# Eight matmuls of a row of zeros in each step of the attention of two layers

## The chip, the cores and the metric

The kernel runs as one program on 1 core of one Trainium2 chip. The metric is the time of one execution on the device in microseconds (us), lower is better. Six engines are named in the profile: PE is TensorE's matmul stream and PEld its weight loads, DVE is VectorE, ACT is ScalarE, POOL is GpSimd, SP is SyncE, which starts the transfers of the weights.

## The reference

The reference computes six transformer layers for 256 tokens of 1024 features, one after the other. Each layer is a feed-forward block, a mixer and a second feed-forward block, all with a residual and a root-mean-square norm. The mixers of the six layers are a gated linear recurrence, a neighbourhood attention (`na`), a latent attention (`mla`), the recurrence again, and twice a mixer of four branches. The change touches the attention of `na` and of `mla` alone. Both have 16 heads; cut to what matters they are

```python
# na: 256 tokens as 4 rows of 64; every window reaches all 4 rows
s = jnp.einsum('bqhd,brkhd->bhqrk', q_r, k_blk).astype(jnp.float32) * scale
s = jnp.where(col_mask[:, None, :], s + bias, NEG_INF)
p = jax.nn.softmax(s.reshape(B, NA_HEADS, GRID_W, win_r * GRID_W), axis=-1)
return jnp.einsum('bhqrk,brkhd->bqhd', p, v_blk)

# mla: dense, q and k have 64 + 32 features, v has 64
s = jnp.einsum('bqhd,bkhd->bhqk', q_b, k).astype(jnp.float32) * scale
p = jax.nn.softmax(s, axis=-1).astype(v.dtype)
return jnp.einsum('bhqk,bkhd->bqhd', p, v)
```

## The kernel before

Activations lie with features on the partitions, as tiles of 128 features by 256 tokens. Weights come as slabs of 1 MB from HBM into three buffers (`raw`), ScalarE rounds each into a high part (`high`, L1047) and VectorE forms the low part (`low`, L1458). A product of weights and activations is three matmuls (`three`, L423 to L425). The order of the work on every engine is written out by hand, engine by engine, and semaphores tie the engines together. Each engine takes its instructions in that order.

The attention of `na` and `mla` is software-pipelined over pairs of heads. TensorE's part is `attention` (L594): a loop of `pairs + 3` = 11 steps for the 8 pairs of 16 heads. In step i TensorE does, in this order,

- the scores of pair i into the banks `acc` (L610; `na` has one term of 64 features, `mla` a term of 64 and one of 32), for i below 8; from i = 2 on it waits first until ScalarE has taken the scores of pair i-2 out of the same banks (`exp_done`);
- the outputs of pair i-3 (L621), from i = 3 on, after a wait for the turned shares of that pair (`pt_ready`), and from pair 2 on for the bank of the pair two before it to be free (`ot_ready`);
- the transposes of the shares of pair i-2 (L629) into the banks `prod`, for i from 2 to 9, with a wait for the shares of each of the two heads (`p_ready`).

VectorE in its own step i adds the bias (L1655, in `na` alone), takes the maxima of pair i (L1656), and scales the exponentials of pair i-1 to shares (L1661 and L1663, which gives `p_ready`); from step 4 on it ends with the low part of an output pair (`low_out`, L1680, which gives `ot_ready`). ScalarE in its step i copies the turned shares of pair i-2 out of `prod` (L1123, which gives `pt_ready`) and takes the exponentials of pair i (L1128), alternating over the two heads: copy, exponentials, copy, exponentials; then it copies out the high part of an output pair (L1133).

The row of zeros, `zero16`, is one partition of 512 elements in bf16, set to zero at the start. The kernel already uses it: `zero` (L450) clears a bank by a matmul of one row and 512 columns. In other places matmuls of few rows are used as well; `spread` (L774), which sends one row for each of 8 heads to the head's features, has 8 rows.

The attention of the last two layers (inside `branches`) has code of its own and isn't touched.

Of the kernel before, what the change touches and what calls it, by code (L numbers as in the profile page):

```python
# [15 lines left out]
P = 128  # L16
T = 256
# [119 lines left out]
def build(nc, W, PRM, CST, START, RPB, XIN, OUT, TOE_ROWS, TOE):  # L137
    ctx = ExitStack()
    with ctx:
        def sb(name, shape, dt=F32):  # L140
            return ctx.enter_context(nc.sbuf_tensor(name, shape, dt))
# [33 lines left out]
        zero16 = sb("zero16", [1, 4 * P], BF16)  # L175
# [4 lines left out]
        prod = [ctx.enter_context(nc.psum_tensor(f"prod{i}", [P, 2, T], F32)) for i in range(2)]  # L180
# [113 lines left out]
        def half64(h):  # L294
            return slice(64 * (h % 2), 64 * (h % 2) + 64)
# [116 lines left out]
        def _(pe):  # L412
# [181 lines left out]
            def attention(kind, heads, scores, values):  # L594

                probs, probsT = buffers[kind]
                pairs = heads // 2
                pe.wait_ge(evac, n_prod[0])
                exps = c.now(exp_done)
                c.up(exp_done, heads)  # L600
                for i in range(pairs + 3):
                    if i < pairs:
                        if i >= 2:
                            pe.wait_ge(exp_done, exps + 2 * (i - 1))
                        terms = len(scores(2 * i, 0))
                        for tt in range(TT):
                            for n in range(terms):
                                for u in range(2):
                                    lhs, rhs = scores(2 * i + u, tt)[n]
                                    last = nc.tensor.matmul(acc[2 * (i % 2) + u][:, tt, :], lhs, rhs, start=(n == 0),  # L610
                                                            stop=(n == terms - 1))
                                    if tt == TT - 1 and n == terms - 1:
                                        last.then_inc(s_done, 1)
                    if i >= 3:
                        pair = i - 3
                        if pair >= 2:
                            pe.wait_ge(ot_ready, ot_base + pair - 1)
                        pe.wait_ge(pt_ready, c.up(pt_ready, 2))
                        for kt in range(TT):
                            for u in range(2):  # L620
                                last = nc.tensor.matmul(stat[pair % 2][half64(u), 0, :], values(2 * pair + u, kt), probsT[u][:, kt, :],  # L621
                                                        start=(kt == 0), stop=(kt == TT - 1))
                        last.then_inc(pv_done, 1)
                    if 2 <= i < pairs + 2:
                        for u in range(2):
                            pe.wait_ge(p_ready, c.up(p_ready))
                            for kt in range(TT):
                                for tt in range(TT):
                                    last = nc.tensor.transpose(prod[u][:, kt, tt * P:(tt + 1) * P],  # L629
                                                               probs[(2 * (i - 2) + u) % 4][:, tt, kt * P:(kt + 1) * P], ident)  # L630
                            last.then_inc(t_done, 1)
# [150 lines left out]
            def na(s):  # L782
# [3 lines left out]
                for j in range(2, 5):  # L786
# [20 lines left out]
                value_part(out, s + 11, 1)  # L807
                pe.wait_ge(norm_ready, c.up(norm_ready, 8))
                attention("na", NA_HEADS,
                          lambda h, tt: [(na_q[half64(h), h // 2, tt * P:(tt + 1) * P], na_k[half64(h), h // 2, :])],  # L810
                          lambda h, kt: na_v[:, kt, h * NA_DIM:(h + 1) * NA_DIM])
# [3 lines left out]
            def mla(s):  # L815
# [56 lines left out]
                for r in range(4):  # L872
                    lengths(r, ml_sqr[:, r, :])
                    if r == 0:
                        for pair in range(2):
                            rotate([ml_qr[:, 2 * pair + i, :] for i in range(2)])
                pe.wait_ge(norm_ready, c.up(norm_ready))
                attention("mla", MLA_HEADS,
                          lambda h, tt: [(ml_qn[half64(h), h // 2, tt * P:(tt + 1) * P], ml_kn[half64(h), h // 2, :]),
                                         (ml_qr[part32(h), h // 4, tt * P:(tt + 1) * P], ml_kr[part32(h), h // 4, :])],  # L880
# [1586 lines left out]
```

## Time and profile before

| | |
|---|---|
| time, median of 3 runs | 3631.4 us (3626.14 to 3635.76) |
| the profiled execution's own time | 3632.14 us |
| span of the profiled execution, first to last instruction | 3629.2 us |
| TensorE (PE) busy | 3498.6 us, 96% of the span |
| VectorE (DVE) busy | 2472.0 us, 68% |
| ScalarE (ACT) busy | 1521.3 us, 42% |
| mean granted TensorE clock | 0.976 |

A granted clock of 1.00 is TensorE's full 2.4 GHz, 0.50 is 1.2 GHz; a value between belongs to a stretch that saw both. In a timeline each row gives the start, the length, engine, line, operation, the tiles written and read, rows by columns of the weights, the shape that streams through, how many instructions are merged into the row, and in square brackets how long the engine was idle before and who released it. Consecutive matmuls overlap, so the distance from one start to the next tells what a group costs, not its length. A matmul in fp32 is two instructions in these counts, one in bf16 is one.

### The profile page before, as it was taken

To read this page: it belongs to the slowest core of one execution; us is meant where nothing else is said; L and a number is where in the kernel's file an instruction comes from. 1 tells how busy PE (TensorE), PEld (TensorE's weight loads), DVE (VectorE), ACT (ScalarE), POOL (GpSimd) and SP (SyncE) were. 2 spreads that over 40 slices of the span, in tenths; PEclk is the share of its full clock that TensorE was granted. 3 is DMA by queue.
4 is the path that set the end of the run, shared out by engine and by line. 5 is a ranking of instruction groups with operands and counts; after the bars stand their busy time and mean duration, and the time that the engine had idled before them with its cause. 6 is when DMAs were issued, how large, how long until landed. Compare 5 with 4: busy or idle time off the path is not lost.

```text
span 3629.2 us, 66212 instructions
## 1 busy us (share of the span) xinstructions
PE 3498.6 (96%) x27769; PEld 3373.8 (93%) x27769; DVE 2472.0 (68%) x2726; ACT 1521.3 (42%) x1510; POOL 189.8 (5%) x148
## 2 busy tenths in 40 slices
PE   8999999998899997799999999999999999999999
PEld 8998899997799997499999989999998999999899
DVE  7668667664766667666766866666777666677766
ACT  4354334342534343443435433433544343354433
POOL 0000011000000000000000000000241000024100
PEclk9999999999999998799999999999999999998999
DMA  6543374543254543035555325455434545543354
GB/s 249 178 177 121 114 222 176 192 176 133 78 195 166 194 170 131 35 140 187 183 185 178 124 94 188 171 195 187 174 129 151 190 168 197 185 174 128 141 196 162
DMA packets 98920, 593.00 MB, mean 163 GB/s; under 512 B 25684, under 2 KB 26836, under 8 KB 27736
## 3 DMA queue, kind: packets, MB, share of 16 engines
q1 hardware_dynamic: 97280, 586.71, 45.5%
q10 hardware_dynamic: 1496, 4.20, 0.3%
q8 instruction: 110, 1.80, 0.2%
q14 instruction: 34, 0.28, 0.0%
HBM read 588.77 MB, written 2.11 MB: 163 GB/s over the span
## 4 chain that ended last, share of the span: by engine, by line
PE 86%; DVE 7%; ACT 3%; issue 2%; DMA 1%; SPq 0%; DVEq 0%; ACTq 0%
PE prod L423 20%; PE prod L424 20%; PE prod L425 20%; PE acc L425 7%; PE acc L423 7%; PE acc L424 7%; DVE low L1458 2%; ACT high L1047 2%; DVE work L1732 1%; PE acc L610 1%; PE acc L914 1%; PE stat L764 0%; DMA work<-start 0%; PE stat L621 0%; PE acc L681 0%
## 5 line engine op out<-in xcount | busy, mean ns | idle before, releaser
L423 PE MATMUL prod<-xh,high 128*128 128x256 f32 x5840 | 1666.1, 285 | 31.1 <-DVE low L1473 13.0
L424 PE MATMUL prod<-xl,high 128*128 128x256 f32 x5840 | 1652.5, 283 | 0.0
L425 PE MATMUL prod<-xh,low 128*128 128x256 f32 x5840 | 1651.8, 283 | 0.0
L1458 DVE TENSOR_TENSOR low<-raw,high 128x2048 fp32r<-128x2048 f32 x537 | 1239.7, 2309 | 560.5 <-ACT high L1047 554.8
L1047 ACT ACTIVATE high<-raw 128x2048 fp32r<-128x2048 f32 x550 | 1049.0, 1910 | 1033.1 <-PE prod L425 575.9
L423 PEld LDWEIGHTS prod<-xh,high 128*128 128x128 f32 x5840 | 1109.0, 190 | 51.0 <-issue 27.5
L424 PEld LDWEIGHTS prod<-xl,high 128*128 128x128 f32 x5840 | 1109.0, 190 | 0.7
L425 PEld LDWEIGHTS prod<-xh,low 128*128 128x128 f32 x5840 | 1108.6, 190 | 0.0
L425 PE MATMUL acc<-ends,low 128*128 128x256 f32 x2112 | 594.8, 282 | 0.0
L423 PE MATMUL acc<-ends,high 128*128 128x256 f32 x2112 | 594.7, 282 | 0.0
L424 PE MATMUL acc<-ends,high 128*128 128x256 f32 x2112 | 594.6, 282 | 0.0
L423 PEld LDWEIGHTS acc<-ends,high 128*128 128x128 f32 x2112 | 397.7, 188 | 0.0
L425 PEld LDWEIGHTS acc<-ends,low 128*128 128x128 f32 x2112 | 397.6, 188 | 0.0
L424 PEld LDWEIGHTS acc<-ends,high 128*128 128x128 f32 x2112 | 397.6, 188 | 0.0
L1104 ACT ACTIVATE sg<-gs 128x512 f32<-128x512 f32 x120 | 75.9, 632 | 553.0 <-DVE gs L1607 553.0
L1607 DVE TENSOR_TENSOR gs<-prod,rstd 128x512 f32<-128x512 f32 x120 | 82.9, 690 | 153.4 <-PE prod L425 153.4
L423 PE MATMUL prod<-ends,high 128*128 128x256 f32 x512 | 152.9, 299 | 17.7 <-DVE work L2065 15.6
L1573 DVE TENSOR_TENSOR sg<-sg,gs 128x512 f32<-128x512 f32 x132 | 93.9, 712 | 92.9 <-ACT sg L1104 83.8
L424 PE MATMUL prod<-ends,high 128*128 128x256 f32 x512 | 150.2, 293 | 0.0
L425 PE MATMUL prod<-ends,low 128*128 128x256 f32 x512 | 149.9, 293 | 0.0
L2216 POOL TENSOR_SCALAR work<-work,prm 128x256 f32<-128x256 f32 x2 | 1.1, 550 | 2540.8 <-DVE low L1458 2540.8
L423 PEld LDWEIGHTS prod<-ends,high 128*128 128x128 f32 x512 | 102.8, 201 | 22.1 <-DVE work L2065 17.3
(215 smaller groups left out, 2844.8 us busy)
## 6 DMA issues: line engine op xcount, KB each, us to landing
raw<-stream SPq DMA_DIRECT2D x550, 1024.0 KB, 4.8
work<-rpb SPq DMA_DIRECT2D x16, 256.0 KB, 6.4
work<-bias_shifted ACTq DMA_DIRECT2D x2, 1024.0 KB, 5.0
cst<-consts SPq DMA_DIRECT2D x1, 1416.0 KB, 12.3
x<-x_in SPq DMA_DIRECT2D x1, 1024.0 KB, 5.2
raw<-stream SPq DMA_DIRECT2D x2, 512.0 KB, 7.2
work<-bias_by_distance ACTq DMA_DIRECT2D x2, 512.0 KB, 4.5
bias_shifted<-work ACTq DMA_DIRECT2D x1, 1024.0 KB, 6.1
```

The source lines that it names most:

```text
L423: nc.tensor.matmul(out, wh, ah, start=start, stop=False, **kw)
L424: nc.tensor.matmul(out, wh, al, start=False, stop=False, **kw)
L425: return nc.tensor.matmul(out, wl, ah, start=False, stop=stop, **kw)
L610: last = nc.tensor.matmul(acc[2 * (i % 2) + u][:, tt, :], lhs, rhs, start=(n == 0), stop=(n == terms - 1))
L914: last = nc.tensor.matmul(acc[2 * (i % 2) + u][:, tt, :], lhs, rhs, start=(n == 0), stop=(n == terms - 1))
L1047: nc.scalar.activation(high[:, s % HIGH, :], raw[:, s % RAW, :], ACT.Copy).then_inc(high_ready, 1)
L1104: nc.scalar.activation(sg[:, :, :], gs[:, :, :], ACT.Sigmoid).then_inc(sig_ready, 1)
L1458: v.tensor_tensor(low[:, s % LOW, :], raw[:, s % RAW, :], high[:, s % HIGH, :].bitcast(F32), ALU.subtract).then_inc(low_ready, 1)
L1573: v.tensor_tensor(sg[:, :, :], sg[:, :, :], gs[:, :, :], ALU.mult).then_inc(vec_step, 1)
L1607: v.tensor_tensor(gs[:, :, :], prod[0][:, :, :], over(rstd[:, :], 2), ALU.mult).then_inc(evac, 1)
L1732: last = v.tensor_tensor(blocks, blocks, factor, ALU.mult)
L2216: nc.gpsimd.tensor_scalar(out, br_u[:, 1, 0:T], par(f"dw{l}", CONV_K), par(f"dwb{l}", 1), ALU.mult, ALU.add).then_inc(pool_step, 1)
```

## The change

Before the transposes of each step 2 to 9 TensorE issues eight matmuls of a row of zeros (1 row, 128 weight columns, 256 columns streamed, bf16) into the first half of the bank `prod[0]`. No wait and no signal is added. The bank is overwritten by the transposes that follow, so the result is unchanged. That makes 64 added matmuls in `na` and 64 in `mla`.

```diff
@@ -622,6 +622,8 @@
                                                         start=(kt == 0), stop=(kt == TT - 1))
                         last.then_inc(pv_done, 1)
                     if 2 <= i < pairs + 2:
+                        for _ in range(8):
+                            nc.tensor.matmul(prod[0][:, 0, :], zero16[:, 0:P], zero16[:, 0:T], start=True, stop=True, skip_group_check=True)
                         for u in range(2):
                             pe.wait_ge(p_ready, c.up(p_ready))
                             for kt in range(TT):
```

## Rows read from the trace of the kernel before

**Rows 1.** The page: the chain of work that ended last, by engine.
```profile
PE 86%; DVE 7%; ACT 3%; issue 2%; DMA 1%; SPq 0%; DVEq 0%; ACTq 0%
```

**Rows 2.** All transposes (L629): TensorE idle before them, us and times, by releaser.
```profile
  DVE work L1663: 1.1, 2
```

**Rows 3.** Timeline of TensorE in the attention of `mla`.
```profile
1500.90 13.91 PE L610 MATMUL acc<-work 64*128 64x256 f32 x48 [6.72 <-DVE work L1915]
1514.74 1.97 PE L629 MATMUL prod<-cst,work 128*128 128x128 f32 x8
1516.64 3.13 PE L610 MATMUL acc<-work 64*128 64x256 f32 x16
...
1524.26 1.08 PE L621 MATMUL stat<-work 128*64 128x256 f32 x8
...
1528.83 1.08 PE L621 MATMUL stat<-work 128*64 128x256 f32 x8
...
1544.74 1.08 PE L621 MATMUL stat<-work 128*64 128x256 f32 x8 [0.83 <-ACT work L1123]
```

**Rows 4.** Timeline of TensorE in the attention of `na`.
```profile
910.13 2.16 PE L629 MATMUL prod<-cst,work 128*128 128x128 f32 x8
...
914.05 1.08 PE L621 MATMUL stat<-work 128*64 128x256 f32 x8
915.07 1.09 PE L629 MATMUL prod<-cst,work 128*128 128x128 f32 x8
...
918.16 1.08 PE L621 MATMUL stat<-work 128*64 128x256 f32 x8 [0.94 <-ACT work L1123]
...
923.84 1.93 PE L621 MATMUL stat<-work 128*64 128x256 f32 x8 [2.51 <-DVE ends L1680]
...
937.69 1.98 PE L621 MATMUL stat<-work 128*64 128x256 f32 x8 [2.33 <-DVE ends L1680]
...
942.13 1.08 PE L621 MATMUL stat<-work 128*64 128x256 f32 x8 [0.78 <-ACT work L1123]
...
945.07 1.08 PE L621 MATMUL stat<-work 128*64 128x256 f32 x8 [0.83 <-ACT work L1123]
```

**Rows 5.** Timeline of ScalarE in one step of the same stage.
```profile
915.76 0.60 ACT L1123 ACTIVATE work<-prod 128x512 f32<-128x512 f32 x1 [0.19 <-PE prod L629]
916.60 0.47 ACT L1128 ACTIVATE work<-acc,small 128x256 f32<-128x256 f32 x1 [0.24 <-DVE small L1656]
...
917.51 0.59 ACT L1123 ACTIVATE work<-prod 128x512 f32<-128x512 f32 x1
```

**Rows 6.** Busy time by engine in stretches; after POOL the granted clock.
```profile
889.60:892.50 2.90, 2.90 (x17) 2.31 (x16) 0.67 (x1) 1.91 (x1) 0.00 (x0) 1.00 0.00 0
893.40:896.60 3.20, 3.20 (x9) 2.53 (x8) 3.20 (x5) 0.00 (x0) 0.00 (x0) 0.50 0.39 95
908.10:913.60 5.50, 5.48 (x22) 3.80 (x24) 5.33 (x15) 3.64 (x14) 0.00 (x0) 0.50 0.12 49
913.80:923.80 10.00, 6.59 (x52) 4.07 (x48) 9.67 (x26) 7.67 (x27) 0.00 (x0) 1.00 0.00 0
924.00:927.20 3.20, 3.20 (x15) 2.08 (x14) 3.10 (x8) 0.41 (x2) 0.00 (x0) 0.50 0.00 0
1500.90:1514.70 13.80, 13.80 (x48) 6.03 (x48) 3.95 (x10) 3.97 (x16) 0.00 (x0) 0.50 0.00 1
1518.00:1540.00 22.00, 22.00 (x156) 12.21 (x154) 13.56 (x41) 13.84 (x49) 0.00 (x0) 1.00 0.00 1
```

**Rows 7.** Timeline of TensorE: matmuls of 8 rows among those of 128.
```profile
889.62 2.96 PE L774 MATMUL acc<-guess,cst 8*128 8x256 f32 x16
```

**Rows 8.** Timeline of TensorE around four matmuls of the row of zeros.
```profile
29.36 1.03 PE L450 MATMUL acc<-zero 1*128 1x512 bf16 x4
30.32 0.39 PE L423 MATMUL prod<-xh,high 128*128 128x256 f32 x1
30.55 0.28 PE L424 MATMUL prod<-xl,high 128*128 128x256 f32 x1
```

## The prediction

> **What bounds the kernel now.** I read the chain of waits first: TensorE makes up 86% of it [rows 1], so an instruction added to TensorE costs its full length wherever no wait swallows it. The question is therefore whether TensorE waits at the place where the zeros are put. The waits of the transposes' line answer it: over both layers TensorE was idle 1.1 us before a transpose for want of the shares, in two places [rows 2]. The change speaks of waits for the shares; there are next to none.
>
> Then I read the two stages as timelines. In `mla`, once the pipeline runs, one step takes 1528.83 - 1524.26 = 4.57 us [rows 3], and TensorE was busy for all of 22.00 us from 1518 to 1540 [rows 6]: it is the bound. In `na` a step takes 918.16 - 914.05 = 4.11 us, with 0.94 us of idle time before the outputs, for ScalarE's copy of the turned shares [rows 4]; VectorE was busy for 9.67 of 10 us there [rows 6], so VectorE sets that stage's pace. Two longer waits, of 2.51 and 2.33 us, are for VectorE's low part of an output [rows 4]. All these waits stand before the outputs, the zeros behind them.
>
> The stretches show the clock. It was 0.50 (1.2 GHz) at the start of both attentions: from 908.1 to 913.6 in `na`, from 1500.9 to 1514.7 in `mla`; it was 1.00 (2.4 GHz) in the steady part, and in `na` it fell to 0.50 once more behind each of the two longer waits (924.0 to 927.2 is the first) [rows 4, 6].
>
> **One visit of the zeros.** The change adds one kind of work: eight zero matmuls of 256 columns, 2048 columns a visit, sixteen visits. The kernel already streams 2048 columns of the same zeros as four matmuls of 512. From their start to that of the next matmul is 30.32 - 29.36 = 0.96 us; that next one is late in its turn, and counting up to the one behind it is 30.55 - 29.36 = 1.19 us, which charges a whole foreign matmul to the zeros [rows 8]. I take 1.10 us at the full clock, since four more instructions and the change between bf16 and fp32 on both sides must cost something, with 0.96 and 1.19 as ends. At 0.50 I take double the columns' part, 2.0 us (ends 1.9 and 2.2). No DMA, wait or signal is added, and no queue but TensorE's.
>
> The Trainium skill, "TensorE: Matmul & The Clock Gate", section "Back-to-back issue gap", gives a matmul its columns at 2.4 GHz plus 2.5 ns, so 109 ns for 256 columns and 0.87 us for eight. An estimate with that figure in place of 1.10 would end near +9 us in place of the +13 below; the rows of this trace, which include the change to and from bf16, are nearer to 1.10.
>
> **`mla`.** In its first visited step (i = 2) the zeros stand behind the scores that end at 1514.74, where the transposes followed without a wait and the clock was still 0.50 [rows 3, 6]: 2.0 us. In the five steps with scores TensorE has no gap: 1.10 each. In the last two visited steps the waits before the outputs (0.83 us) are for ScalarE's copies of the transposes [rows 3], which come later by what the zeros delay the transposes; the wait moves along and hides nothing: 1.10 each. Sum: 2.0 + 7 x 1.10 = 9.7 us (ends 1.9 + 7 x 0.96 = 8.6 and 2.2 + 7 x 1.19 = 10.5).
>
> **`na`.** Here there is idle time, but the zeros sit inside a loop between two engines. The outputs (1.02, from 914.05 to 915.07) are followed by the transposes, ScalarE copies the first head's, does one head's exponentials, copies the second's, and only then may the next outputs start, at 918.16 [rows 4, 5]. From the transposes' start to those outputs it took 3.09 us, of which 0.24 was ScalarE waiting for VectorE [rows 5], so 2.85 at least. With the zeros the loop is 1.02 + 1.10 + 2.85 = 4.97 us, over VectorE's 4.11 (somewhat more where its step ends with a low part): TensorE and ScalarE together become the bound. What is late next are the copies of the turned shares; VectorE waits for the scores behind them.
>
> From the first outputs (914.05) to the last (945.07) there are seven intervals, 31.02 us [rows 4]. Five hold exponentials: 5 x 4.97 = 24.9. Two don't: they took 945.07 - 942.13 = 2.94 without zeros, so 2 x 4.04 = 8.1. Together 33.0, +1.9 us, little because the two long waits go: the outputs that waited for VectorE until 923.84 are now themselves later than that (914.05 + 1.4 + 2 x 4.97 = 925.4), TensorE stays busy, and the slow stretches behind those waits should go with them. Before the first outputs the visit of i = 2 costs 2.0 us at the low clock [rows 4, 6], less at most the 1.1 us of waits for shares [rows 2]: between 0.9 and 2.1, I take 1.4. `na`: +3.3 us (ends: at 0.96, 5 x 4.83 + 2 x 3.90 - 31.02 + 0.9 = 1.8; at 1.19, 5 x 5.06 + 2 x 4.13 - 31.02 + 2.1 = 4.6). Should both slow stretches stay, each holds 0.9 more for outputs, 0.9 for transposes and 0.9 for zeros: 5.4 us on top.
>
> **Sum.** 9.7 + 3.3 = 13.0 us. The profiled execution's own time is 3632.1 us (span 3629.2), 0.7 above the median of the runs, so 3645 us, +0.37%. About 0.3%, 11 us, is what a measurement of this kernel can tell from no change: the forecast lies just beyond it.
>
> **What the zeros do to the clock.** If they are meant to keep TensorE warm, this trace speaks against it. From 889.62 TensorE ran 16 matmuls of 8 rows; it was busy for all 2.90 us from 889.6 to 892.5, at 1.00, and soon after them the clock fell: 0.50 from 893.4 to 896.6, again with TensorE busy throughout [rows 6, 7]. The scores of `mla`, of 64 and 32 rows, ran 13.8 us without a gap and never raised it [rows 3, 6]; it rose only when transposes of 128 rows had come. Matmuls that fill few rows seem to count for little. One row is fewer still.
>
> The Trainium skill, same page, section "What's actually happening", says that the clock follows how busy TensorE has lately been, with no word of rows. By that rule zeros are as good as work and the sum of 13.0 stands; by the rows they can delay a rise, which is the second case below.
>
> **The rivals.**
> *First, the forecast:* full price in `mla`, part of it hidden in `na`, the clock about as before: 3642 to 3650, the upper end with the rise in `mla` one step later.
> *Second, the clock stays low in `mla`.* Outputs, zeros, transposes, scores: the zeros now split the two groups of 128 rows from each other just where the clock has to rise. A step at 0.50 takes 13.91 / 3 = 4.6 for the scores, 1.9 for the transposes (1516.64 - 1514.74), 1.9 for the outputs as in `na`'s slow stretch, 2.0 for zeros: 10.4 [rows 3, 4], against 4.57 + 1.10 = 5.7. Each slow step adds 4.7. One: 3650; all five and a slow tail of two steps at 2.7 each: 23.5 + 5.4, 3674. For it: rows 7 and the 13.8 us at 0.50. Against it: the transposes still come in one group, with scores behind them, and that raised the clock before.
> *Third, the other side, not slower:* the zeros overlap their neighbours. They fill one row of the array and could run beside the matmuls around them; no row here shows that. At 0.5 us a visit `na` is back at VectorE's pace (about +0.5) and `mla` costs 1.0 + 7 x 0.5 = 4.5: 3637. It decides below 0.96 to 1.0 us a visit, where the sum passes 11 us. Against it: outputs fill all 128 rows and transposes all rows and columns, and the four zeros took 0.96 us [rows 3, 8]. At its extreme, zeros that cost nothing, the change does nothing: 3632.
> *A gain* would need the zeros free and `na`'s two slow stretches gone: some 2 to 3 us, far below 11.
>
> **How the numbers follow.** The first case gets 0.53, the second 0.25, the third 0.22. The time is the first's, 3645. The range for 8 in 10 takes from the third case 3638 upward and from the second up to 3668: 3638 to 3668; the likeliest case alone is 3642 to 3650. Slower by over 0.3%: all of the second and four fifths of the first, with a little rounding 0.68; within 0.3%: the rest of the first and nearly all of the third, 0.30; faster 0.02.
>
> **What the profile after would show.** A new line of 128 matmuls of 1 row and 256 columns. Right: in `mla` the distance of one step's outputs to the next is near 5.7 us with TensorE without a gap; in `na` near 5.0 us, VectorE idle before its bias line, no wait of over 2 us before the outputs and no fall of the clock there. The waits for the shares are gone, and worth nothing. Second case: a granted clock of 0.50 in `mla` past the second visited step, steps near 10 us. Third: less than 0.9 us from the first zero to the first transpose at the full clock. Wrong altogether if the attention of `mla` gets shorter, or if the time changes in stages without zeros.

## The result, and the profile after

With the zeros the kernel takes 3673.12 us (median of 4 runs, 3672.73 to 3673.9) against 3628.77 us (4 runs, 3622.7 to 3635.76, the three given for the kernel before and one more): a ratio of 1.0126, 95% interval 1.0109 to 1.0143, some 44 us slower. The forecast was 3645, its range ended at 3668, and its second rival gave 3674. The profiled execution took 3672.73 us (span 3670.9), 41.7 us more in the span than the one before. Lines below the edit have moved by two: the zeros are L626, the transposes L631.

First the same views of the page as before (span, the granted clock in 40 slices, the chain by engine):

```profile
span 3670.9 us, 66468 instructions
PE 3542.7 (97%) x27897; PEld 3396.2 (93%) x27897; DVE 2472.0 (67%) x2726; ACT 1520.9 (41%) x1510; POOL 190.3 (5%) x148
...
PEclk9999999998899998679999999999999999999999
...
PE 87%; DVE 7%; ACT 3%; issue 2%; DMA 1%; SPq 0%; DVEq 0%; ACTq 0%
```

The chain by engine hardly differs from [rows 1], and TensorE's busy share rose from 96 to 97%: nothing here looks like a new stall. What differs is the clock, with slices of 8 and 8 where the attention of `na` is and 6 and 7 where that of `mla` is; the same row of the kernel before has one 7 there:

```profile
PEclk9999999999999998799999999999999999998999
```

So the next view cuts the span into five stretches: up to `na`'s first scores, `na`'s attention up to the first matmul of its output projection, from there to `mla`'s first scores, `mla`'s attention, and the rest. The second, fourth and fifth of them, after:

```profile
902.99:957.18 54.19, 42.87 (x256) 27.43 (x256) 37.63 (x89) 26.48 (x89) 0.00 (x0) 0.77 0.06 20
...
1512.55:1598.39 85.84, 82.03 (x321) 43.20 (x321) 24.44 (x72) 26.08 (x88) 0.00 (x0) 0.50 0.00 1
1598.39:3670.90 2072.51, 2036.98 (x16473) 1988.89 (x16473) 1421.08 (x1514) 879.50 (x812) 150.00 (x126) 0.99 0.46 168
```

and the same three of the kernel before (columns as in [rows 6]: length, busy time of PE, PEld, DVE, ACT and POOL, granted clock, DMA share, GB/s):

```profile
901.64:947.09 45.45, 31.20 (x193) 20.21 (x193) 37.08 (x89) 26.84 (x89) 0.00 (x0) 0.85 0.07 24
...
1500.90:1549.70 48.80, 44.47 (x257) 23.96 (x257) 24.45 (x72) 25.87 (x88) 0.00 (x0) 0.83 0.00 1
1549.70:3629.20 2079.50, 2044.27 (x16473) 1994.82 (x16473) 1421.39 (x1514) 879.51 (x812) 148.96 (x126) 0.98 0.47 167
```

The differences of all five are +1.35 (902.99 - 901.64), +8.74, +1.56 (555.37 - 553.81), +37.04 and -6.99, together 41.7. Nine tenths of the loss lie in `mla`, whose mean clock went from 0.83 to 0.50, and there PE's busy time grew by 37.56 us, so the time went into busy TensorE and not into waiting. The last stretch has the same 16473 matmuls in both; its PE time is 7.29 us less, at a mean clock of 0.99 against 0.98. That is the clock's own spread between executions, and it flatters the change; the runs of the kernel before spread over 13 us.

TensorE's timeline of `mla` after, which answers [rows 3]:

```profile
1512.55 13.91 PE L610 MATMUL acc<-work 64*128 64x256 f32 x48 [6.82 <-DVE work L1917]
1526.25 1.91 PE L626 MATMUL prod<-zero 1*128 1x256 bf16 x8
1528.09 1.97 PE L631 MATMUL prod<-cst,work 128*128 128x128 f32 x8
1529.99 4.68 PE L610 MATMUL acc<-work 64*128 64x256 f32 x16
1534.60 1.97 PE L621 MATMUL stat<-work 128*64 128x256 f32 x8
1536.51 1.88 PE L626 MATMUL prod<-zero 1*128 1x256 bf16 x8
...
1544.83 1.98 PE L621 MATMUL stat<-work 128*64 128x256 f32 x8
```

and its clock from there on, as a stretch:

```profile
1526.00:1597.60 71.60, 68.58 (x276) 37.03 (x271) 20.06 (x61) 21.84 (x72) 0.00 (x0) 0.50 0.00 0
```

The first scores take 13.91 us as before, and then the clock never rises: 0.50 (1.2 GHz) through all steps, with TensorE busy for 68.58 of 71.60 us. A step, outputs to outputs, is 1544.83 - 1534.60 = 10.23 us: 4.61 for scores, 1.90 for transposes, 1.91 for outputs, 1.81 for zeros. The Trainium skill, "TensorE: Matmul & The Clock Gate", section "What's actually happening", lets the clock follow how busy TensorE has lately been; this stretch does not agree, unless a matmul of one row doesn't count as busy.

TensorE's timeline of `na`, which answers [rows 4]:

```profile
911.49 1.88 PE L626 MATMUL prod<-zero 1*128 1x256 bf16 x8
913.30 1.97 PE L631 MATMUL prod<-cst,work 128*128 128x128 f32 x8
...
918.75 1.04 PE L626 MATMUL prod<-zero 1*128 1x256 bf16 x8
919.72 1.09 PE L631 MATMUL prod<-cst,work 128*128 128x128 f32 x8
...
922.46 1.08 PE L621 MATMUL stat<-work 128*64 128x256 f32 x8 [0.58 <-ACT work L1125]
...
927.28 1.08 PE L621 MATMUL stat<-work 128*64 128x256 f32 x8 [0.67 <-ACT work L1125]
...
941.75 1.57 PE L621 MATMUL stat<-work 128*64 128x256 f32 x8 [1.74 <-ACT work L1125]
```

A visit at the full clock is 919.72 - 918.75 = 0.97 us, at 0.50 913.30 - 911.49 = 1.81. A step is 4.82 us. Each of these waits is for ScalarE's copies; the two long ones for VectorE are gone, as the prediction had it. But the clock behaved otherwise:

```profile
908.20:918.20 10.00, 8.73 (x38) 5.56 (x40) 8.96 (x23) 5.97 (x22) 0.00 (x0) 0.50 0.18 77
918.40:942.20 23.80, 19.45 (x153) 12.98 (x150) 21.36 (x56) 15.30 (x53) 0.00 (x0) 1.00 0.00 1
942.40:962.60 20.20, 17.71 (x78) 12.35 (x76) 2.39 (x7) 3.70 (x10) 0.00 (x0) 0.50 0.00 1
```

It rose 4.6 us later than before (913.6 there, 918.2 here), 1.35 of it because the stage began later, and fell again in the tail, behind the wait of 1.74 us, where only transposes, outputs and zeros are left. The waits of the transposes for the shares came down from 1.1 [rows 2] to 0.6 us:

```profile
  DVE work L1665: 0.6, 2
```

That is all that the change gained on those waits.

### The profile page after: what moved, and what is told of

It reads as the page before. It is cut to its first block, busy times and chain, and to the rows that moved or that the text cites. A ratio compares the mean times of both kernels' runs of the same rounds, so it can differ in the third digit from the quotient of the medians.

```text
span 3670.9 us, 66468 instructions
## 1 busy us (share of the span) xinstructions
PE 3542.7 (97%) x27897; PEld 3396.2 (93%) x27897; DVE 2472.0 (67%) x2726; ACT 1520.9 (41%) x1510; POOL 190.3 (5%) x148
## 3 DMA queue, kind: packets, MB, share of 16 engines
q8 instruction: 111, 1.82, 0.2%
## 4 chain that ended last, share of the span: by engine, by line
PE 87%; DVE 7%; ACT 3%; issue 2%; DMA 1%; SPq 0%; DVEq 0%; ACTq 0%
PE prod L423 20%; PE prod L424 19%; PE prod L425 19%; PE acc L423 7%; PE acc L424 7%; PE acc L425 7%; DVE low L1460 2%; ACT high L1049 2%; DVE work L1734 1%; PE acc L610 1%; PE stat L621 1%; PE acc L916 1%; PE prod L626 1%; PE prod L631 1%; PE stat L766 0%
```

## The experiments

One theory and its rivals stood after this. The theory is called rows (A in the later expectations): a visit of one row counts for the clock like idle time, so at 1.2 GHz each step now holds 1.9 us more in which nothing of 128 rows runs, and the clock stays down. Its rivals: the length of the zeros alone (any eight matmuls of that size would do it); something in their values; or an active effect (B in the later expectations), zeros that hold or pull the clock down themselves. Each ratio below is against runs of the kernel before on the same chip; "stage" is the length from the first scores to the first matmul of the output projection (before: `na` 45.45, `mla` 48.80 us; after: 54.19 and 85.84).

**Zeros of 128 rows.** Same columns, same count, same place:

```diff
-        zero16 = sb("zero16", [1, 4 * P], BF16)
+        zero16 = sb("zero16", [P, 4 * P], BF16)
```

(the zeros of the kernel before still take one row of it).

> The eight matmuls of each visit keep their place, their 256 columns and their zeros, but fill 128 rows of the array, not one. Theory rows (matmuls of one row count for little in the clock, so the visits split the work that raises it): the clock rises in mla within about 5 us of the first transposes as it did before, steps of mla take about 5.55 us (4.57 + 0.97), and the kernel is 8 to 18 us slower than before. Rival values (zeros count for little, however many rows): mla stays at 1.2 GHz, steps of 10.2 us, +44 us. Rival time (any 1.9 us more in a step keeps the clock low): the same, +44 us.

3636.96 against 3632.49 us, ratio 1.0017 (1.0007 to 1.0026), +4.5 us at the medians. Stages: `na` 46.18, `mla` 55.44. TensorE in `mla`:

```profile
1516.22 1.89 PE L626 MATMUL prod<-zero 128*128 128x256 bf16 x8
1517.90 1.66 PE L631 MATMUL prod<-cst,work 128*128 128x128 f32 x8
...
1522.01 1.08 PE L621 MATMUL stat<-work 128*64 128x256 f32 x8
1523.03 1.05 PE L626 MATMUL prod<-zero 128*128 128x256 bf16 x8
1523.91 1.04 PE L631 MATMUL prod<-cst,work 128*128 128x128 f32 x8
```

The clock rises in the first visited step (at 1519.1) and stays, and a step takes 1527.41 - 1522.01 = 5.40 us. The same columns in 128 rows cost a tenth of what one row costs: the length of the zeros is not the cause. The total stayed below what was expected; in the profiled execution `na` is only 0.7 us longer, where the zeros of one row gave +8.7. The visit took 0.88 us, a little less than with one row.

**A row of ones** in place of the row of zeros:

```diff
-   nc.tensor.matmul(prod[0][:, 0, :], zero16[:, 0:P], zero16[:, 0:T], start=True, stop=True, skip_group_check=True)
+   nc.tensor.matmul(prod[0][:, 0, :], one16[:, 0:P], one16[:, 0:T], start=True, stop=True, skip_group_check=True)
```

> The visits keep one row but stream a row of ones against a row of ones. Theory rows: as with zeros, mla at 1.2 GHz throughout, steps of 10.2 us, about +44 us (within 6). Rival values: the clock rises in mla as before, steps of 5.55 us, +8 to +18 us. Rival time: +44 us.

3672.53 us, ratio 1.0116 (1.0099 to 1.0133); stages 54.15 and 85.84, those of the zeros to 0.04 us. The values play no part.

**The visits ahead of the outputs** from the second visited step on, so that outputs and transposes stand together again:

```diff
+                        if i < pairs + 2:
+                            for _ in range(8):
+                                nc.tensor.matmul(prod[0][:, 0, :], zero16[:, 0:P], zero16[:, 0:T], start=True, stop=True, skip_group_check=True)
                         for kt in range(TT):
...
-                        for _ in range(8):
+                        for _ in range(8 if i == 2 else 0):
```

> The same sixteen visits of one row of zeros, but from step 3 on ahead of the outputs, so that outputs, transposes and the next scores follow one another without zeros between; step 2 is as in the change. Theory rows, with the split as the cause: the clock rises in mla by the third visited step, +10 to +22 us in all. Rival time: the step at 1.2 GHz is as long as with the change, so it stays low, +44 us.

3650.74 us, ratio 1.0064 (1.0045 to 1.0084); stages 48.08 and 63.65. In `mla` the clock rose at 1535.3, two slow steps in, and fell at 1559.1 in the tail. So `mla` lost 14.85 us here, not 37.04, with the same number of zeros. But place is not all that this edit changes, for the zeros now stand behind scores of 32 rows:

```profile
1539.94 2.38 PE L610 MATMUL acc<-work 64*128 64x256 f32 x14
1541.85 0.50 PE L621 MATMUL prod<-zero 1*128 1x256 bf16 x3
1542.16 0.38 PE L610 MATMUL acc<-work 32*128 32x256 f32 x2
1542.19 0.70 PE L621 MATMUL prod<-zero 1*128 1x256 bf16 x5
```

Three zeros start ahead of the last two scores, which stand before them in the program, and from the first score to the outputs (1542.83) it is 2.89 us, where scores alone take 2.52 at this clock: this visit cost 0.37 us, not 0.97. It is so in three of the five steps with scores from the second visited one on, and in the first of them, still at 0.50, it made the way from transposes to transposes 9.10 us (1532.05 - 1522.95) and not 10.23. The run therefore doesn't tell the place of the zeros from the length of the step.

**No visit in the first visited step:**

```diff
-                        for _ in range(8):
+                        for _ in range(8 if i > 2 else 0):
```

> No visit in step 2, seven visits from step 3 on, where the change has them. If the low clock of mla is only kept, not made, by the zeros: without the first visit it rises near 3 us after the first transposes as before, and stays at 2.4 GHz through the later visits: +6 to +14 us. If zeros in the running steps pull it down: it falls again, 25 us or more.

3651.25 us, ratio 1.0061 (1.0043 to 1.0079); stages 52.52 and 60.04. Timeline of `mla`:

```profile
1525.67 1.97 PE L631 MATMUL prod<-cst,work 128*128 128x128 f32 x8
1527.57 3.41 PE L610 MATMUL acc<-work 64*128 64x256 f32 x16
1530.91 1.08 PE L621 MATMUL stat<-work 128*64 128x256 f32 x8
```

The first transposes, free of zeros, raise the clock as in [rows 3], within the scores behind them. From there on all running steps take 5.54 us (1536.45 - 1530.91), 4.57 + 0.97, at 1.00: a clock that is up isn't pulled down by the visits in the running steps. It fell in the tail of both layers (938.9 and 1560.1), which I had not put into the expectation, and so the total missed it by some 5 us.

**Each layer alone:**

```diff
-                        for _ in range(8):
+                        for _ in range(8 if kind == "na" else 0):
```

> The zeros in the attention of na alone. Theory rows: the stage gets some 8.7 us longer as in the profile of the change, with a slow start of the projection behind it some 3 us more: +7 to +13 us. Rival (the cost is in na as much as in mla): +20 us or more.

3636.08 us, ratio 1.0018 (1.0006 to 1.0030), +4.4 us; stages 54.19 and 49.12.

> The zeros in the attention of mla alone. Theory rows: mla runs at 1.2 GHz throughout whatever na does before it, +33 to +42 us, and with the run of na alone the two add up to the whole change within 5 us. Rival (na's delay shifts mla into an unlucky moment of the clock): +9 to +15 us.

3665.07 us, ratio 1.0098 (1.0080 to 1.0116), +33.4 us; stages 43.41 and 85.85. The two parts add up: 37.9, where the whole change gave 41.5 against the same runs of before. `na` alone came out lower than expected and lower than its stage, which is 8.7 us longer in the profiled execution; the interval (2 to 11 us) holds both. And the stage without zeros took 43.41 here and 45.45 before: its own falls differ from one execution to the next.

**A warm start without visits.** The kernel before, with 56 matmuls of 128 rows of zeros where TensorE waits for `mla`'s queries anyway:

```diff
+                for _ in range(56):
+                    nc.tensor.matmul(acc[3][:, 0, :], zero16[:, 0:P], zero16[:, 0:T], start=True, stop=True, skip_group_check=True)
                 pe.wait_ge(norm_ready, c.up(norm_ready))
                 attention("mla", MLA_HEADS,
```

> The kernel before, without the zeros in the steps, but with 56 matmuls of 128 rows of zeros (256 columns) in TensorE's wait of 6.7 us for the norm ahead of the first scores of mla. Theory rows: matmuls of 128 rows hold the clock at 2.4 GHz, so the scores of pairs 0 to 2 take about 7.6 us, not 13.9, and the stage is 6 to 8 us shorter: 5 to 8 us faster than before. Rival (scores of 64 and 32 rows can't hold the clock without transposes among them): it falls within the scores, 1 to 4 us faster. If the matmuls outlast the wait: 0 to 3 us slower.

3619.72 (9 runs) against 3631.64 us, ratio 0.9971 (0.9961 to 0.9981): 11.9 us faster than the kernel before, faster than any other version here, and more than the 5 to 8 us expected. The stage of `mla` took 41.48 us:

```profile
1493.81 6.32 PE L878 MATMUL acc<-zero 128*128 128x256 bf16 x56
1500.65 5.12 PE L610 MATMUL acc<-work 64*128 64x256 f32 x32 [0.53 <-DVE work L1917]
```

The 32 scores that took 9.27 us at 0.50 (two thirds of 13.91) take 5.12 at 1.00. The stage accounts for 7.3 of the 11.9 us; the rest lies in stretches that this edit doesn't touch, 2.0 of it in `na` by the two profiled executions, and why is not shown. The matmuls of 128 rows held a clock that had just risen and did not have to raise it: it was 0.50 from 1492.0 to 1493.8, ahead of them, and 0.99 while they ran. In the kernel before it was up at that place too (1.00 from 1494.3 to 1496.0) and fell in the wait (a mean of 0.64 from 1496.0 to 1500.9).

**A pause in place of the zeros.** In the kernel before TensorE waits, at the place of each visit, for three operations of GpSimd on a spare tile (TensorE's side of the edit):

```diff
                     if 2 <= i < pairs + 2:
+                        pe.wait_ge(pause_done, c.up(pause_done))
```

> No zeros: in their place TensorE waits for three GpSimd operations of about 0.55 us each, started by the outputs (in step 2 by the scores), a pause of about 2 us at either clock. Theory rows, at its strongest (to the clock a matmul of one row is like no matmul): mla stays at 1.2 GHz, steps of about 10.4 us, +42 to +55 us. Rival (zeros do more to the clock than a pause of their length): the clock rises within the first steps, mla runs steps of 6.6 us, +20 to +32 us in all.

3703.25 us (2 runs), +71.6 us, ratio 1.0198 (1.0178 to 1.0219), stages 76.31 and 89.38. The pause came out at 3.4 us, not 2, and so the run doesn't answer its question: the clock rose and fell by turns in every second step. It does show that "the further apart, the lower the clock" would be too simple.

**A pause of the right length**, in `mla` alone: two operations, of 256 and 144 columns.

> No zeros: in mla alone TensorE waits at the place of each visit for two operations of GpSimd, by the durations of the pause before (about 1.0 us for 256 columns, this time 256 and 144 columns) some 1.9 us, nearly as long as a visit at 0.50 (1.88). Theory A (a visit of one row counts for the clock like idle time, and what matters is that outputs and transposes are held apart at 1.2 GHz): the clock stays at 0.50 through the steps, which take about 10.3 us, mla some 86 to 92 us, the kernel 33 to 42 us above the kernel before. Theory B (the row of zeros holds the clock down, a gap doesn't): the clock rises within the first two visited steps, running steps take about 6.5 us (4.57 + 1.9), mla takes 48.8 + 8 x 1.9 + one slow step = some 64 to 69 us, the kernel 15 to 20 us above the kernel before.

3667.52 us, ratio 1.0106 (1.0087 to 1.0124); stages 45.47 and 86.70. Timeline and clock of `mla`:

```profile
1525.61 1.98 PE L622 MATMUL stat<-work 128*64 128x256 f32 x8
1529.41 1.97 PE L632 MATMUL prod<-cst,work 128*128 128x128 f32 x8 [1.82 <-POOL newt L2222]
...
1535.92 1.98 PE L622 MATMUL stat<-work 128*64 128x256 f32 x8
```

```profile
1521.00:1589.90 68.90, 52.36 (x201) 27.42 (x200) 19.37 (x54) 21.39 (x71) 10.98 (x14) 0.50 0.00 0
```

An idle gap of 1.82 us in the place of a visit of 1.81 us: step 10.31 against 10.23, stage 86.70 against 85.85 (zeros in `mla` alone), clock 0.50 throughout in both, and +37.6 against +33.4 us, with intervals that overlap. This is the most direct answer of the study: at this place eight matmuls of one row are worth no more to the clock than TensorE standing still.

**Four zeros** a visit:

```diff
-                        for _ in range(8):
+                        for _ in range(4):
```

> Four zeros a visit in place of eight, in both layers. If the price were the columns alone, it would be half of the visits' own price: 16 x 0.48 = 7.8 us at most. Theory A (the time between outputs and transposes at 1.2 GHz decides whether the clock rises): a visit takes 0.95 us at 0.50, the clock rises in a running step of mla instead of never, the stage takes 52 to 65 us, and the kernel lies 6 to 22 us above the kernel before. Theory B (any zeros between outputs and transposes, however few, hold the clock down for the whole of mla): steps of 9.3 us, mla about 79 us, the kernel 30 to 36 us above the kernel before.

3647.78 us, ratio 1.0052 (1.0033 to 1.0072); stages 50.42 and 57.74.

```profile
1530.40 1.03 PE L626 MATMUL prod<-zero 1*128 1x256 bf16 x4
1531.36 1.97 PE L631 MATMUL prod<-cst,work 128*128 128x128 f32 x8
...
1536.38 1.08 PE L621 MATMUL stat<-work 128*64 128x256 f32 x8
```

With 0.96 us between outputs and transposes the clock rises in the second visited step (at 1534.5), and the steps behind it take 5.10 us (1541.48 - 1536.38). Half the zeros cost `mla` 8.9 us in place of 37.

**The whole change with a warm start.** The 56 matmuls of 128 rows ahead of the wait for the queries, and the visits of one row as they are:

> The whole change, and besides it the 56 matmuls of 128 rows of zeros ahead of mla's attention, which held the clock at 1.00 through its scores when there was no visit in the steps. Theory A (a row of zeros cannot raise the clock, but steps that start at 1.00 keep it, since outputs and transposes of 128 rows come in each of them): mla's running steps take 4.57 + 0.97 = 5.54 us, and the stage 41.48 + 8 x 0.97 = 49.2 us, up to 55 if the clock falls in the tail, in place of 85.84; the whole kernel lies from 0 to 12 us above the kernel before (na's visits alone gave +4.5). Theory B (the visits of one row by themselves pull the clock down in every step): the clock falls again within the first running steps, the steps go back to 10.2 us, the stage takes over 70 us and the kernel is 25 us or more above the kernel before.

The ten runs fell into two groups: four from 3635.76 to 3644.14 us and six from 3673.92 to 3683.84, against 3629.97 (ratio 1.0087, 1.0052 to 1.0122). The profiled execution, 3674.34 us, is of the upper group. There the wait took 1.98 us:

```profile
1504.97 6.28 PE L880 MATMUL acc<-zero 128*128 128x256 bf16 x56
1513.23 13.44 PE L610 MATMUL acc<-work 64*128 64x256 f32 x48 [1.98 <-DVE work L1919]
```

The clock fell at 1513.6, with the scores, before any visit, and never came back: the stage took 85.37 us. So the start was cold again, and this execution doesn't tell the theories apart. That the lower group is executions in which the clock held is likely: its mean clock over the whole execution was 0.976 to 0.978, that of the upper group 0.965 to 0.968, and the kernel before has 0.974 to 0.979, the whole change 0.965 to 0.968. No execution of the lower group was profiled.

**The same, without the gap:** 28 more such matmuls behind the wait.

```diff
                 pe.wait_ge(norm_ready, c.up(norm_ready))
+                for _ in range(28):
+                    nc.tensor.matmul(acc[3][:, 0, :], zero16[:, 0:P], zero16[:, 0:T], start=True, stop=True, skip_group_check=True)
```

> As the run with the visits and the warm-up, with 28 more matmuls of 128 rows of zeros behind the wait for the queries, so that nothing separates them from the scores (that wait, of 1.98 us, let the clock fall at 1513.6 in the profiled execution there). They cost about 28 x 0.11 = 3.1 us on the path. Theory A (one row of zeros only fails to raise the clock; steps that start at 1.00 keep it): the first scores run at 1.00, running steps take 5.54 us, the stage of mla takes 49 to 55 us, and the kernel lies, against the kernel before, at na's +4.5, plus 3.1, plus 49.2 - 48.8 = 0.4, plus up to 6 for a fall in the tail: +8 to +14 us, with no execution above +20. Theory B (the visits of one row pull the clock down by themselves): it falls within the first running steps, the stage takes over 70 us and the kernel is 30 us or more above.

3644.97 (6 runs, 3639.78 to 3648.88) against 3627.15 us, ratio 1.0043 (1.0029 to 1.0057). The stage of `mla` took 53.90 us:

```profile
1511.60 3.23 PE L883 MATMUL acc<-zero 128*128 128x256 bf16 x28 [0.76 <-DVE work L1921]
1514.76 5.12 PE L610 MATMUL acc<-work 64*128 64x256 f32 x32
...
1527.12 1.08 PE L621 MATMUL stat<-work 128*64 128x256 f32 x8
1528.13 1.04 PE L626 MATMUL prod<-zero 1*128 1x256 bf16 x8
1529.11 1.09 PE L631 MATMUL prod<-cst,work 128*128 128x128 f32 x8
...
1532.66 1.08 PE L621 MATMUL stat<-work 128*64 128x256 f32 x8
```

All eight visits are there, and the running steps take 5.54 us at 1.00; the clock falls only in the tail (at 1555.5), behind a wait of 1.74 us. The same zeros, in a stage that starts at 1.00, cost 0.97 us a step. The total is a few us above what was expected, and one execution was 21.7 us above the median of before, not 20: `na`'s stage was at its longer length (54.13) in this one, and the start of `mla`'s projection ran on at 0.50, until 1572.7.

## Why the prediction was wrong

**What failed is the choice of the likeliest case.** The forecast priced sixteen visits at the clock of before, and put the second rival, the clock that stays low in `mla`, at 0.25. The step that turned it was the sentence against that rival: "the transposes still come in one group, with scores behind them, and that raised the clock before". They do come so at 1528.09, and the clock did not rise, neither there nor in the seven groups of transposes behind it. What the runs showed in its place: with a visit of one row ahead of them such groups no longer raise the clock (0.50 throughout, 85.84 us), with a visit of 128 rows at the same place they do (55.44 us). Of the evidence for the rival the 13.8 us of scores at 0.50 had been read rightly and weighed too little. The fall behind the matmuls of 8 rows [rows 6, 7] is weaker than it looked: in the 3 us behind the same sixteen matmuls the clock fell in nine of the fourteen profiled executions and stayed at 1.00 in five (a row of ones, visits ahead of the outputs, `mla` alone, the warm start without visits, and the warm start without the gap).

**The rival itself was sized well.** It gave a step of 10.4 us (4.6 + 1.9 + 1.9 + 2.0), measured 10.23, with only the zeros smaller (1.81); it gave 3674 us, measured 3673.12. That the two totals agree so closely is partly luck: `na`'s stage cost 8.7 us, not 3.3, the starts of both output projections ran on at 0.50 (until 962.6 and 1604.2), and 7 us came back in the untouched last stretch. The range ended at 3668, below the rival's own number, because only part of its chance was left inside; that cut is the second fault.

**The visit** was taken as 1.10 us at the full clock and measured 0.97, near the lower end of 0.96; at 0.50 as 2.0 and measured 1.81, under the lower end of 1.9. The Trainium skill, "TensorE: Matmul & The Clock Gate", section "Back-to-back issue gap", by its formula for the isolated gap of a warm matmul, makes 0.87 us of eight such matmuls (an estimate); the visits of 128 rows agree, at 0.88, and those of one row took 0.97.

**`na`.** Right: the loop of TensorE and ScalarE (4.97 forecast, 4.82 measured) and the end of both long waits for VectorE. Wrong: "the slow stretches behind those waits should go with them". A slow stretch came in the tail instead, and the rise came 3.3 us later into the stage (15.2 us from its start, not 12.0), so the stage cost +8.74 in the profiled execution, close to the 3.3 + 5.4 that the prediction named if both slow stretches stayed, but by luck, for they did not stay. What the tail did to the clock was foreseen nowhere.

**The tail's wait** was misread: the prediction gives `mla`'s last two visited steps waits of 0.83 us before the outputs, and the first of these waits is 1.74 us:

```profile
1541.81 1.08 PE L621 MATMUL stat<-work 128*64 128x256 f32 x8 [1.74 <-ACT work L1123]
```

In the kernel before the clock stays at 1.00 behind it (1541 to 1549).

**That the zeros hide nothing** was right: the waits for the shares were worth 1.1 us in all, and are worth 0.6 now.

**The third rival**, zeros that overlap their neighbours at 0.5 us a visit, is out at the place of the change: 0.97 us wherever the clock was up. Behind scores of 32 rows they did overlap, at 0.37 us (the run with the visits ahead of the outputs).

**What the runs show of the cause.** Not the values (a row of ones: the same stages to 0.04 us), not the length of the work (128 rows: `mla` 55.44 in place of 85.84), not an active pull in the running steps (zeros on a warm stage: steps of 5.54 us at 1.00), but time without full rows at a place where the clock still has to rise (a pause of the same length: 86.70). The start of the stage weighs most: spare the first visited step and 26 of `mla`'s 37 us are gone.

**What stays open.** Why just this spacing holds the clock down for the whole stage. In [rows 3] and in the run without the first visit, one group of transposes with scores behind it raised the clock 3 to 4 us after its start; in the whole change the same group, behind the zeros, did not. The pause of 3.4 us, longer than a visit, let it rise in every second step. So it isn't the distance alone, and these runs don't say what else. No visit of a number of rows between 1 and 128 was tried, and outputs and transposes were never taken apart. Why the tail falls in most versions with visits of one row, and not with 128 rows, was not tried by itself either; the clock held behind the same wait of 1.74 us in `mla` of the kernel before, with 128 rows and with four zeros. In `na` of the whole change and in `mla` of three other versions (no visit in the first step, visits ahead of the outputs, warm start without the gap) a wait of 1.74 us ends 0.5 to 2.2 us ahead of it.

## What to carry to other kernels

Before TensorE is kept busy with filler, look in the trace at what the granted clock did after work of the filler's own shape: here, matmuls of one row were to the clock as good as a gap, and they cost their columns besides. Filler of 128 rows, put into a wait that is there anyway and right ahead of a stage that starts at 1.2 GHz, won 11.9 us, 7.3 of them in that stage; it has to reach up to the stage, since a gap of 1.98 us behind it was enough to lose all of it once. And a rival that gives a step time twice as long deserves a range that reaches it, even at a chance of one in four.

## What the runs showed of the hardware that was not expected

- TensorE was busy for 68.58 of 71.60 us in `mla` and its clock stayed at 0.50; with 52.36 of 68.90 us busy (the pause) it stayed there too.
- 56 matmuls of zeros with 128 rows, 6.3 us, had the scores of 64 and 32 rows that began 0.53 us behind them run at 1.00 from the start (warm start without visits); such scores, which by themselves ran 13.8 us at 0.50 without raising the clock, did not lower it either in the 7.7 us that followed (5.12 + 2.60).
- Eight zeros of one row cost 0.97 us between outputs and transposes at the full clock, and 0.37 us behind scores of 32 rows, which they overlapped.
- The loss is steep in the number of zeros: four a visit lengthened `mla` by 8.9 us, eight by 37.0.
- One kernel can fall into two groups of times 30 us apart (3636 to 3644 and 3674 to 3684 us); in the one execution of the upper group that was profiled a clock that fell 0.4 us into the first scores cost the whole stage.
